# The recurrent branch's projection on the unsplit weights: one fp32 product in place of three products of split parts

## The chip, the cores and the metric

The kernel runs on the 8 cores of one Trainium2 chip. Each core computes 128 of the 1024 output rows, and there is no traffic between cores. The metric is the device time of the slowest core in microseconds (us). The kernel before takes 360.66 us, the median of 3 runs (360.37 to 361.54).

## The reference

One layer of a streaming encoder with width 1024. A layer norm of the inputs `h` is projected by `W_in`. From the projection come a gated linear recurrence (branch A, 4 heads of 128) and a sliding-window attention (branch B, 8 query heads of 64), each 512 wide. Then:

```
m = sigmoid(gate_A) * (out_a @ w_proj_a) + sigmoid(gate_B) * (out_b @ w_proj_b)   # 512 -> 1024 each
h = LayerNorm(alpha*h + m @ w_o)                                                  # 1024 -> 1024
h = LayerNorm(alpha*h + relu(h @ w_up)^2 @ w_down)                                # 1024 -> 4096 -> 1024
```

All in float32. The product that is changed is `out_a @ w_proj_a`: 128 rows by 512 by 1024 on each core.

## The kernel before, in words

**Split products.** Every big product is made in the type fp32r from parts: a matrix w is split as `w_hi = w` rounded to fp32r (ScalarE, a copy, L819) and `w_lo = w - w_hi` (VectorE, L1083), the activations likewise, and TensorE adds hi*hi, hi*lo and lo*hi in PSUM (`product`, L454 through the helper `mm`). One step of contraction (128 deep, 512 columns) is three matmuls. Small products of the recurrence and of the attention use both operands in plain fp32, without parts.

**Granules and units.** The weights are laid out in 118 granules of 128 partitions x 1024 values (512 KB). A granule holds two contraction steps of 512 columns. They are brought in in order by SyncE (`granule`, L378) into 12 slots of `w_raw`; `w_lo` has the same addresses as `w_raw` and replaces it in place. A slot's next granule may be issued once TensorE is done with the earlier one (`granule_done`). A unit is one product for one bank of PSUM. Those that matter here, with their granules:

```
gate2 30-33 | gate3 34-37 | pb0 38,39 | pb1 40,41 | pa0 42,43 | pa1 44,45 |
wo00 46,47 | wo10 48,49 | wo01 50,51 | wo11 52,53 | up0 54-57 | up1 58-61 | ...
```

`pb` is `w_proj_b`, `pa` is `w_proj_a`, the number being the half of the 1024 columns. `wo{c}{kg}` is `w_o`, column half c, contraction half kg. Granules 46 to 57 go to the slots that gate3, pb0, pb1, pa0 and pa1 leave.

**Order written by hand.** Each engine is one queue in program order; how many granules it has split by a point is given by `w_high(n)` on ScalarE and `w_low(n)` on VectorE (all granules below n that are not done yet). On VectorE the order around the change is:

```
gate(2); w_low(44); gate(3); o_gated (4 heads, needs GpSimd's orms); gated_attention(0)   # mb, needs pb0
wait act_oaT; oaT_lo; w_low(46); gated_attention(1); w_low(49)                              # needs pb1
merged(0); w_low(50); merged_low(0); merged(1); w_low(51); merged_low(1); w_low(55); LayerNorm 1 ...
```

`gate(n)` adds the bias to a gate's product; TensorE may overwrite that bank only then, so pb1 waits for `gate(3)`. `orms` is the inverse root mean square of the recurrent outputs, made by two small instructions of GpSimd (L1538, L1539). `merged(n)` needs pa{n} (L1419, L1421), `merged_low(kg)` makes the low part of the transposed merged rows `mT` (L1425).

On TensorE the order is gate3, pb0, the first granule of pb1, the four transposes of `o_gated` (L540), the second granule of pb1, pa0, the first granule of pa1, the transposes of merged half 0 (`ma`, L540), the second granule of pa1, wo00, the transposes of merged half 1, wo10, wo01, wo11, then 12 small matmuls that only keep the engine busy, then the feed-forward part (up and down units). pa0 waits for `act_oaT` and `dve_oaT` (both parts of the transposed outputs). ScalarE copies the transposed outputs to `oaT_hi`, then splits granules 46 to 51, then makes `mT_hi` for half 0.

Of the kernel before, what the change touches and what calls it, by code (L numbers as in the profile page):

```python
# [17 lines left out]
P = 128  # L18
# [6 lines left out]
HEADS = 4  # L25
QH = 8
FF = 4096
HALF = 512
# [17 lines left out]
F32 = mybir.dt.float32  # L46
F32R = mybir.dt.float32r
ALU = mybir.AluOpType
# [6 lines left out]
UNITS, BLOCKS = [], []  # L55
# [54 lines left out]
U = {name: n for n, (name, _) in enumerate(UNITS)}  # L110
# [7 lines left out]
def slot_of(g):  # L118

    if g < N_RES:  # L120
        return RING + g
    if g < N_A:
        return (g - N_RES) % RING
    return [4, 5, 6, 7, 8, 9, 10, 11, 2, 3, 0, 1][(g - N_A) % SLOTS]


def earlier_in_slot(g):
    same = [m for m in range(g) if slot_of(m) == slot_of(g)]
    return (same[-1] if same else None), len(same)
# [2 lines left out]
LAST_UNIT = {g: n for n, (_, ids) in enumerate(UNITS) for g in ids}  # L132


def build(nc, x_own, x_ext, x_prior, ln_emb_g, ln_emb_b, weights, b_gate, lb_logits, a_norm_g, sink, ln1_g, ln1_b,
          ln2_g, ln2_b, c_ident, c_tri, c_mask, c_rope, c_valid, out):
    b_gate, a_norm_g, sink = b_gate[0], a_norm_g[0], sink[0]
# [5 lines left out]
    def sb(name, shape, dt=F32, at=None):  # L143
        o = base[0] if at is None else at
        nbytes = 4 * int(np.prod(shape[1:]))
        t = nc.alloc_sbuf_tensor_at(name, shape, dt, offset=o)
        if at is None:
            base[0] = (o + nbytes + 31) // 32 * 32
        assert o + nbytes <= limit, (name, o + nbytes)
        return t  # L150


    w_hi = sb("w_hi", [P, SLOTS, GRAN], F32R)
    at_raw = base[0]
    w_raw = sb("w_raw", [P, SLOTS, GRAN])
    w_lo = sb("w_lo", [P, SLOTS, GRAN], F32R, at=at_raw)
# [16 lines left out]
    at_prior = base[0]  # L173
# [4 lines left out]
    kk = sb("kk", [P, HALF])  # L178
    eD = sb("eD", [P, HALF])
    vv = sb("vv", [P, 2, HALF])  # L180
    oaT_hi = sb("oaT_hi", [P, HEADS, P], F32R, at=at_prior)
    oaT_lo = sb("oaT_lo", [P, HEADS, P], F32R, at=at_prior + 4 * HALF)
    mb = sb("mb", [P, 2, HALF], at=at_prior + 8 * HALF)
    ma = sb("ma", [P, 2, HALF], at=at_prior + 16 * HALF)

# [86 lines left out]
    ps = ps_guard.__enter__()  # L272
# [3 lines left out]
    def sem(name):  # L276
        names[name] = nc.semaphore(name)
        return names[name].__enter__()
# [10 lines left out]
    act_whi, dve_wlo = sem("act_w_hi"), sem("dve_w_lo")  # L289

    pe_unit, pe_quarter, pe_w, pe_hT, pe_D, pe_KV = (sem(n) for n in (
        "pe_unit", "pe_quarter", "pe_granule", "pe_hT", "pe_D", "pe_KV"))
# [12 lines left out]
    act_pqT, act_prob, act_es, act_PT, act_obT, act_gate, act_o, act_oaT, act_mT, act_h1T, act_ur, act_us, act_uT = (  # L305
        sem(n) for n in ("act_pqT", "act_prob", "act_sinkexp", "act_probT", "act_obT", "act_gate", "act_o", "act_oaT",
                         "act_mT", "act_h1T", "act_relu", "act_us", "act_uT"))
# [4 lines left out]
    dve_f, dve_fk, dve_kd, dve_S, dve_gg, dve_kwin, dve_nb, dve_snk, dve_ob, dve_obT = (  # L312
        sem(n) for n in ("dve_f", "dve_k", "dve_kd", "dve_S", "dve_gg", "dve_kwin", "dve_negmax", "dve_sink", "dve_ob",
                         "dve_obT"))
    dve_gate, dve_oa, dve_oaT, dve_mb, dve_m, dve_mT, dve_h1, dve_h1T, dve_uT, dve_out = (
        sem(n) for n in ("dve_gate", "dve_oa", "dve_oaT", "dve_mb", "dve_m", "dve_mT", "dve_h1", "dve_h1T",
                         "dve_uT", "dve_out"))
    dve_wo = sem("dve_wo")

# [4 lines left out]
        eng.wait_ge(pe_unit, U[name] + 1)  # L324

    def hi_sem(g):
        return act_whi, g + 1

    def lo_sem(g):
        return dve_wlo, g + 1  # L330

    def landed(eng, g):
        eng.wait_ge(w_landed[slot_of(g)], 16 * (earlier_in_slot(g)[1] + 1))


    counted = [g for n, (_, ids) in enumerate(UNITS) for g in ids[:-1] if LAST_UNIT[g] == n]

    def granule_done(eng, g):
# [113 lines left out]
    def _(pe):  # L452
# [85 lines left out]
        def transpose4(bank, src, done, rows=P):  # L538
            for h in range(HEADS):
                last = nc.tensor.transpose(ps[0:rows, bank, P * h:P * (h + 1)], src(h), ident[:, :])  # L540
            last.then_inc(done, 1)
# [187 lines left out]
        def branch(name, hi, lo, free, after={}):  # L729
            pe.wait_ge(*free)  # L730
            product(name, ps[:, U[name] % 2, :], lambda k: (hi[:, k, :], lo[:, k, :]), 0, after=after)
# [5 lines left out]
        def transpose_merged(kg):  # L737
            pe.wait_ge(dve_m, kg + 1)
            transpose4(6 + kg, lambda h: ma[:, kg, P * h:P * (h + 1)], pe_mT)

        branch("pb0", obT_hi, obT_lo, (dve_gate, 3))
        branch("pb1", obT_hi, obT_lo, (dve_gate, 4), {0: transpose_outputs})
        pe.wait_ge(act_oaT, 1)
        pe.wait_ge(dve_oaT, 1)
        branch("pa0", oaT_hi, oaT_lo, (dve_mb, 1))
        branch("pa1", oaT_hi, oaT_lo, (dve_mb, 2), {0: lambda: transpose_merged(0)})
        for kg in range(2):
            pe.wait_ge(act_mT, kg + 1)
            pe.wait_ge(dve_mT, kg + 1)
# [64 lines left out]
    def _(act):  # L814
# [3 lines left out]
        def copy(dst, src):  # L818
            return fn(dst, src, ACT.Copy)  # L819

        def w_high(upto):

            for g in range(given[0], min(upto, NG)):
                landed(act, g)
                copy(w_hi[:, slot_of(g), :], w_raw[:, slot_of(g), :]).then_inc(act_whi, 1)
            given[0] = max(given[0], upto)

        def hT_high(i):
# [44 lines left out]
        def decays(c):  # L873
# [4 lines left out]
            fn(eD[0:rows, :], ps[0:rows, 4, :], ACT.Exp).then_inc(act_eD, 1)  # L878

        w_high(1)  # L880
        hT_high(0)
        w_high(8)
        taken("own_f", fpre[:, :])
        w_high(10)
        taken("own_i", pv[:, :])
        w_high(12)
# [129 lines left out]
        for h in range(HEADS):  # L1016
            ins = fn(o_squares[:, h, :], ps[:, 6, P * h:P * (h + 1)], ACT.Square, accum_out=osum[:, h:h + 1])
# [2 lines left out]
        gate(3)  # L1020
        w_high(46)
        act.wait_ge(pe_oaT, 1)
        copy(oaT_hi[:, :, :].rearrange("p h n -> p (h n)"), ps[:, 7, :]).then_inc(act_oaT, 1)
        w_high(52)
        for kg in range(2):
            act.wait_ge(pe_mT, kg + 1)
# [35 lines left out]
    def _(dve):  # L1062
        V = nc.vector
# [14 lines left out]
        def w_low(upto):  # L1078

            for g in range(given[0], min(upto, NG)):  # L1080
                dve.wait_ge(*hi_sem(g))
                s = slot_of(g)
                V.tensor_tensor(w_lo[:, s, :], w_raw[:, s, :], w_hi[:, s, :].bitcast(F32), ALU.subtract  # L1083
                                ).then_inc(dve_wlo, 1)
            given[0] = max(given[0], upto)

        def row_stats(i, halves, count, first=0):
# [309 lines left out]
        def gated_attention(n):  # L1397
            unit_done(dve, f"pb{n}")
            dve.wait_ge(act_gate, 4)
            V.tensor_tensor(mb[:, n, :], ps[:, U[f"pb{n}"] % 2, :], gates[:, 2 + n, :], ALU.mult).then_inc(dve_mb, 1)  # L1400
# [4 lines left out]
        for h in range(HEADS):  # L1405
            ins = V.scalar_tensor_tensor(o_gated[:, h, :], ps[:, 6, P * h:P * (h + 1)], orms[:, h:h + 1],
                                         gg[:, P * h:P * (h + 1)], ALU.mult, ALU.mult)
        ins.then_inc(dve_oa, 1)
        gated_attention(0)
        dve.wait_ge(act_oaT, 1)  # L1410
        V.tensor_tensor(oaT_lo[:, :, :].rearrange("p h n -> p (h n)"), ps[:, 7, :],
                        oaT_hi[:, :, :].rearrange("p h n -> p (h n)").bitcast(F32), ALU.subtract).then_inc(dve_oaT, 1)
        w_low(46)
        gated_attention(1)
        w_low(49)

        def merged(n):
            unit_done(dve, f"pa{n}")
# [235 lines left out]
```

## Time and profile before

| | |
|---|---|
| time, median of 3 runs | 360.66 us |
| profiled execution, its own time | 360.52 us |
| its span on core 0, the slowest | 358.5 us |
| spans of the 8 cores | 353.1 to 358.5 us |
| mean granted TensorE clock | 0.909 on core 0, up to 0.928 |
| TensorE / VectorE / ScalarE busy | 91% / 76% / 58% |
| chain that ended last, by engine | TensorE 59%, VectorE 24%, DMA 5%, ScalarE 4% |
| DMA | 73.75 MB, mean 206 GB/s |

Times in the trace are us from the start of the span. The time lies 2.0 us above the span. A matmul's record is longer than the distance to the next one, because matmuls overlap; what one costs in a stream is the distance from start to start. `PEclk` is the granted TensorE clock as a share of full speed (2.4 GHz). The stretch of the change is 206 to 235 us; the feed-forward part runs from 248 us to the end.

### The profile page before, as it was taken

The page shows a single profiled execution, that of the slowest core. Times are in us where ns is not written, and L with a number is a line of the kernel's source. Part 1 is how long each engine was busy: PE and PEld are TensorE (multiplying, and loading weights), DVE is VectorE, ACT ScalarE, POOL GpSimd, SP SyncE. Part 2 cuts the span into 40 slices and gives each one's busy share as a digit, 9 for nine tenths or more (in the row PEclk, how much of TensorE's full clock was granted, in tenths as well). Part 3 has the DMA queues.
Part 4 walks back from the last instruction along what each step waited for, and adds up shares of the span by engine and source line. Part 5 has one row for each costly group of instructions (what it writes and reads, how often), then busy time and mean ns, then how long its engine had stood idle before and what let it go on. Part 6 is the DMA issues. An engine that isn't in the chain of part 4 may idle for free.

```text
span 358.5 us, 4384 instructions; the slowest of 8 cores (353.1 to 358.5 us)
## 1 busy us (share of the span) xinstructions
PE 327.7 (91%) x1649; PEld 265.5 (74%) x1649; DVE 273.1 (76%) x366; ACT 209.6 (58%) x279; POOL 31.5 (9%) x44
## 2 busy tenths in 40 slices
PE   2698999989979999999999979798999999999991
PEld 2486558768868787878788867586788888888881
DVE  1789679998981858885617897786897778769675
ACT  1465766646740567546517978270869659757730
POOL 1010007900010001000000050001000000000001
PEclk9788999989998999999999987897988889889897
DMA  7998640735326100044999996786699999999901
GB/s 164 357 341 245 209 125 3 205 117 177 87 94 177 59 0 2 0 118 102 316 297 321 316 303 204 202 265 198 191 299 325 324 338 319 324 346 340 346 14 59
DMA packets 22628, 73.75 MB, mean 206 GB/s; under 512 B 4048, under 2 KB 4432, under 8 KB 22480
## 3 DMA queue, kind: packets, MB, share of 16 engines
q1 hardware_dynamic: 22608, 73.48, 65.7%
q8 instruction: 13, 0.21, 0.3%
q14 instruction: 7, 0.06, 0.1%
HBM read 72.39 MB, written 1.05 MB: 205 GB/s over the span
## 4 chain that ended last, share of the span: by engine, by line
PE 59%; DVE 24%; DMA 5%; ACT 4%; issue 3%; SPq 2%; POOL 1%; POOLq 0%; DVEq 0%; ACTq 0%
PE ps L454 55%; DVE w_lo L1083 8%; DMA w_raw<-in_weights 5%; PE ps L540 2%; ACT w_hi L819 2%; DVE xb L1096 1%; SPq L378 1%; DVE hT_lo L1120 1%; DVE stats L1089 1%; PE ps L534 1%; DVE log_lo L1150 1%; DVE X L1252 1%; DVE X L1251 1%; POOL rstd L1539 1%; DVE eD L1158 1%
## 5 line engine op out<-in xcount | busy, mean ns | idle before, releaser
L1083 DVE TENSOR_TENSOR w_lo<-w_raw,w_hi 128x1024 fp32r<-128x1024 f32 x118 | 137.9, 1224 | 6.0 <-ACT w_hi L819 5.9
L819 ACT ACTIVATE w_hi<-w_raw 128x1024 fp32r<-128x1024 f32 x118 | 116.5, 1051 | 25.1 <-DMA w_raw<-in_weights 24.9
L454 PE MATMUL ps<-w_hi,hT_hi 128*128 128x512 f32 (+2 forms) x280 | 114.8, 410 | 5.8 <-DVE w_lo L1083 2.3
L454 PE MATMUL ps<-w_lo,hT_hi 128*128 128x512 f32 (+2 forms) x280 | 112.3, 401 | 0.0
L454 PE MATMUL ps<-w_hi,hT_lo 128*128 128x512 f32 (+2 forms) x280 | 112.0, 400 | 0.0
L454 PEld LDWEIGHTS ps<-w_hi,hT_hi 128*128 128x128 f32 (+1 forms) x280 | 54.2, 194 | 21.9 <-issue 7.1
L454 PEld LDWEIGHTS ps<-w_hi,hT_lo 128*128 128x128 f32 (+1 forms) x280 | 54.2, 194 | 13.0 <-issue 0.3
L454 PEld LDWEIGHTS ps<-w_lo,hT_hi 128*128 128x128 f32 (+1 forms) x280 | 53.9, 193 | 11.5 <-issue 0.3
L454 PE MATMUL ps<-w_hi,uT_hi 128*128 128x512 f32 (+1 forms) x68 | 28.1, 413 | 0.0
L454 PE MATMUL ps<-w_lo,uT_hi 128*128 128x512 f32 (+1 forms) x68 | 27.3, 402 | 0.0
L454 PE MATMUL ps<-w_hi,uT_lo 128*128 128x512 f32 (+1 forms) x68 | 27.3, 402 | 0.0
L1538 POOL TENSOR_SCALAR rstd<-mv 128x1 f32<-128x1 f32 x11 | 4.7, 424 | 230.2 <-DVE mv L1463 136.4
L819 ACT ACTIVATE hT_hi<-ps 128x1024 fp32r<-128x1024 f32 (+2 forms) x13 | 10.7, 826 | 17.8 <-PE ps L762 10.8
L1130 DVE TENSOR_TENSOR sg<-sg,omlrow 128x512 f32<-128x512 f32 (+1 forms) x8 | 5.5, 685 | 17.7 <-ACT sg L849 17.7
L849 ACT ACTIVATE sg<-ps 128x512 f32<-128x512 f32 (+1 forms) x8 | 4.7, 594 | 21.5 <-PE ps L454 21.5
L1039 ACT ACTIVATE ur<-ps 128x512 f32<-128x512 f32 x8 | 4.8, 598 | 20.6 <-PE ps L454 20.6
L1501 DVE TENSOR_TENSOR uT_lo<-ps,uT_hi 128x512 fp32r<-128x512 f32 x8 | 5.5, 690 | 14.3 <-ACT uT_hi L819 14.3
L454 PEld LDWEIGHTS ps<-w_hi,uT_lo 128*128 128x128 f32 x68 | 14.0, 206 | 2.6
L454 PEld LDWEIGHTS ps<-w_hi,uT_hi 128*128 128x128 f32 x68 | 14.1, 207 | 2.3
L454 PEld LDWEIGHTS ps<-w_lo,uT_hi 128*128 128x128 f32 x68 | 14.1, 207 | 2.3
L1096 DVE SCALAR_TENSOR_TENSOR xb<-xb,mv,lng 128x1024 f32<-128x1024 f32 x8 | 10.7, 1344 | 4.7 <-POOL rstd L1539 4.7
L1120 DVE TENSOR_TENSOR hT_lo<-ps,hT_hi 128x1024 fp32r<-128x1024 f32 x8 | 9.7, 1218 | 4.4 <-ACT hT_hi L819 4.3
(215 smaller groups left out, 404.5 us busy)
## 6 DMA issues: line engine op xcount, KB each, us to landing
w_raw<-in_weights SPq DMA_DIRECT2D x118, 512.0 KB, 6.8
xb<-in_x_prior SPq DMA_DIRECT2D x7, 512.0 KB, 7.5
gates<-in_b_gate SPq DMA_DIRECT2D x1, 1024.0 KB, 6.3
lng<-in_ln_g SPq DMA_DIRECT2D x2, 512.0 KB, 8.7
lnb<-in_ln_b SPq DMA_DIRECT2D x2, 512.0 KB, 9.8
xb<-in_x_own SPq DMA_DIRECT2D x2, 256.0 KB, 3.7
lng<-in_ln_emb_g SPq DMA_DIRECT2D x1, 512.0 KB, 8.1
lnb<-in_ln_emb_b SPq DMA_DIRECT2D x1, 512.0 KB, 8.9
```

Source lines behind the costliest of these rows:

```text
L378: sp.dma_start(w_raw[:, slot_of(g), :], weights[g]).then_inc(w_landed[slot_of(g)], 16)
L454: return nc.tensor.matmul(o, lhsT, rhs, start=start, stop=stop, skip_group_check=True)
L540: last = nc.tensor.transpose(ps[0:rows, bank, P * h:P * (h + 1)], src(h), ident[:, :])
L819: return fn(dst, src, ACT.Copy)
L849: fn(sg[0:rows, :], ps[0:rows, U[name] % 2, :], ACT.Sigmoid).then_inc(act_unit, 1)
L1039: fn(ur[:, b % 2, :], ps[:, b % 2, :], ACT.Relu).then_inc(act_ur, 1)
L1083: V.tensor_tensor(w_lo[:, s, :], w_raw[:, s, :], w_hi[:, s, :].bitcast(F32), ALU.subtract).then_inc(dve_wlo, 1)
L1096: link(V.scalar_tensor_tensor(tile, tile, mv[:, i % 2, 0:1], g, ALU.subtract, ALU.mult))
L1120: V.tensor_tensor(hT_lo[:, s, :, :].rearrange("p k n -> p (k n)"), ps[:, 2:4, :].rearrange("p b n -> p (b n)"), hT_hi[:, s, :, :].rearrang ...
L1130: link(V.tensor_tensor(sg[0:rows, :], sg[0:rows, :], omlrow[0:rows, :], ALU.mult))
L1501: V.tensor_tensor(uT_lo[:, b % 2, :, :].rearrange("p k n -> p (k n)"), ps[:, 6 + b % 2, :], uT_hi[:, b % 2, :, :].rearrange("p k n -> p (k ...
L1538: link(G.tensor_scalar(dst, src, scale, eps, ALU.mult, ALU.add))
```

## The change

The granules of `w_proj_a` (42 to 45) are no longer split. TensorE multiplies them as loaded, in plain fp32, with one plain fp32 copy `oaT` of the transposed outputs: one matmul instruction where there were three. ScalarE's four copies `w_hi`, VectorE's four subtractions `w_lo` and the subtraction `oaT_lo` are left out, and the counts that the other granules are waited for by are shifted. On VectorE `w_low(49)` becomes `w_low(47)`, so that granules 47 and 48 are split after `merged(0)`, by the `w_low(50)` there.

```diff
+RAW = [g for name in ("pa0", "pa1") for g in UNITS[U[name]][1]]
...
-    oaT_hi = sb("oaT_hi", [P, HEADS, P], F32R, at=at_prior)
-    oaT_lo = sb("oaT_lo", [P, HEADS, P], F32R, at=at_prior + 4 * HALF)
+    oaT = sb("oaT", [P, HEADS, P], at=at_prior)
...
     def hi_sem(g):
-        return act_whi, g + 1
+        return act_whi, g + 1 - sum(m < g for m in RAW)
...
+        def raw_branch(name, free, between=lambda: None):
+
+            pe.wait_ge(*free)
+            u = U[name]
+            ids = UNITS[u][1]
+            for at, g in enumerate(ids):
+                landed(pe, g)
+                for k in range(2):
+                    ins = mm(ps[:, u % 2, :], oaT[:, 2 * at + k, :], w_raw[:, slot_of(g), HALF * k:HALF * (k + 1)],
+                             at == k == 0, at == k == 1)
+                if at == 0:
+                    ins.then_inc(pe_w, 1)
+                    between()
+            ins.then_inc(pe_unit, 1)
...
         pe.wait_ge(act_oaT, 1)
-        pe.wait_ge(dve_oaT, 1)
-        branch("pa0", oaT_hi, oaT_lo, (dve_mb, 1))
-        branch("pa1", oaT_hi, oaT_lo, (dve_mb, 2), {0: lambda: transpose_merged(0)})
+        raw_branch("pa0", (dve_mb, 1))
+        raw_branch("pa1", (dve_mb, 2), lambda: transpose_merged(0))
...
             for g in range(given[0], min(upto, NG)):
-                landed(act, g)
-                copy(w_hi[:, slot_of(g), :], w_raw[:, slot_of(g), :]).then_inc(act_whi, 1)
+                if g not in RAW:
+                    landed(act, g)
+                    copy(w_hi[:, slot_of(g), :], w_raw[:, slot_of(g), :]).then_inc(act_whi, 1)
...
-        copy(oaT_hi[:, :, :].rearrange("p h n -> p (h n)"), ps[:, 7, :]).then_inc(act_oaT, 1)
+        copy(oaT[:, :, :].rearrange("p h n -> p (h n)"), ps[:, 7, :]).then_inc(act_oaT, 1)
...
             for g in range(given[0], min(upto, NG)):
-                dve.wait_ge(*hi_sem(g))
-                s = slot_of(g)
-                V.tensor_tensor(w_lo[:, s, :], w_raw[:, s, :], w_hi[:, s, :].bitcast(F32), ALU.subtract
-                                ).then_inc(dve_wlo, 1)
+                if g not in RAW:
+                    dve.wait_ge(*hi_sem(g))
+                    s = slot_of(g)
+                    V.tensor_tensor(w_lo[:, s, :], w_raw[:, s, :], w_hi[:, s, :].bitcast(F32), ALU.subtract
+                                    ).then_inc(dve_wlo, 1)
...
-        dve.wait_ge(act_oaT, 1)
-        V.tensor_tensor(oaT_lo[:, :, :].rearrange("p h n -> p (h n)"), ps[:, 7, :],
-                        oaT_hi[:, :, :].rearrange("p h n -> p (h n)").bitcast(F32), ALU.subtract).then_inc(dve_oaT, 1)
         w_low(46)
         gated_attention(1)
-        w_low(49)
+        w_low(47)
```

`lo_sem` changes as `hi_sem` does, and the semaphore `dve_oaT` is gone.

## Rows read from the trace of the kernel before

**Rows 1.** Chain that ended last, in order of time, core 0: start, length, what

```profile
236.89 2.35 DVE w_lo L1083 x2
...
244.31 0.49 POOL rstd L1538
...
269.83 11.99 PE ps L454 x48
```

**Rows 2.** Timeline of all engines, core 0, 206 to 235 us: start, length, engine

```profile
206.32 6.89 DVE L1083 TENSOR_TENSOR w_lo<-w_raw,w_hi 128x1024 fp32r<-128x1024 f32 x6
...
209.49 3.78 POOL L1538 TENSOR_SCALAR orms<-osum 128x4 f32<-128x4 f32 x1 [55.00 <-ACT o_squares L1017]
...
213.87 0.68 PE L454 MATMUL ps<-w_hi,obT_hi 128*128 128x512 f32 x1 [2.17 <-DVE gates L1366]
...
214.40 1.13 DVE L1406 SCALAR_TENSOR_TENSOR o_gated<-ps,orms,gg 128x128 f32<-128x128 f32 x4 [0.58 <-POOL orms L1539]
...
217.57 0.60 ACT L819 ACTIVATE oaT_hi<-ps 128x512 fp32r<-128x512 f32 x1 [1.20 <-PE ps L540]
...
218.21 0.69 DVE L1411 TENSOR_TENSOR oaT_lo<-ps,oaT_hi 128x512 fp32r<-128x512 f32 x1 [2.09 <-ACT oaT_hi L819]
...
219.00 0.52 PE L454 MATMUL ps<-w_hi,oaT_hi 128*128 128x512 f32 x1
...
225.09 0.68 DVE L1419 TENSOR_TENSOR ma<-ps,gates 128x512 f32<-128x512 f32 x1
...
226.55 0.66 PE L540 MATMUL ps<-ident,ma 128*128 128x128 f32 x4 [2.56 <-DVE ma L1421]
...
228.99 0.63 PE L454 MATMUL ps<-w_hi,mT_hi 128*128 128x512 f32 x1
...
232.75 0.60 PE L540 MATMUL ps<-ident,ma 128*128 128x128 f32 x4
...
234.02 0.69 DVE L1425 TENSOR_TENSOR mT_lo<-ps,mT_hi 128x512 fp32r<-128x512 f32 x1 [2.23 <-ACT mT_hi L819]
```

**Rows 3.** Timeline of TensorE, core 0: neighbouring matmuls of pb1, and of pa0

```profile
215.20 0.63 PE L454 MATMUL ps<-w_hi,obT_hi 128*128 128x512 f32 x1
...
215.63 0.63 PE L454 MATMUL ps<-w_lo,obT_hi 128*128 128x512 f32 x1
...
219.35 0.43 PE L454 MATMUL ps<-w_lo,oaT_hi 128*128 128x512 f32 x1
...
219.61 0.43 PE L454 MATMUL ps<-w_hi,oaT_lo 128*128 128x512 f32 x1
```

**Rows 4.** Windows of core 0: stretch, length, busy of five engines, PEclk, DMA, GB/s

```profile
209.20:211.40 2.20, 2.20 (x10) 1.71 (x8) 2.20 (x3) 2.10 (x4) 1.91 (x1) 0.81 1.14 324
...
214.00:217.00 3.00, 3.00 (x9) 2.32 (x10) 1.72 (x5) 2.37 (x3) 0.36 (x1) 0.51 0.72 281
...
219.00:222.00 3.00, 3.00 (x13) 2.51 (x13) 3.00 (x4) 3.00 (x5) 0.00 (x0) 0.81 0.58 139
...
247.00:254.00 7.00, 5.37 (x18) 4.03 (x17) 4.19 (x7) 3.13 (x6) 0.00 (x0) 0.66 0.35 118
...
262.00:282.00 20.00, 20.00 (x85) 16.58 (x85) 17.03 (x16) 13.13 (x18) 0.00 (x0) 0.85 1.01 327
```

**Rows 5.** Timeline of TensorE, core 0, around a plain fp32 matmul of 512 columns

```profile
153.50 1.02 PE L454 MATMUL ps<-vmb,probmT 128*128 128x512 f32 x2
154.45 1.15 PE L454 MATMUL ps<-vwin,probT 128*64 128x64 f32 x32
```

**Rows 6.** Groups by line and shape, TensorE's matmuls, then its weight loads

```profile
L454 PE MATMUL ps<-vmb,probmT 128*128 128x512 f32 x2 | 1.0, 590 | 0.0
...
L454 PEld LDWEIGHTS ps<-w_hi,hT_hi 128*128 128x128 f32 x264 | 52.7, 199 | 20.0 <-issue 6.9 <-DVE w_lo L1083 2.9
...
L454 PEld LDWEIGHTS ps<-vmb,probmT 128*128 128x128 f32 x2 | 0.4, 188 | 0.1
```

**Rows 7.** Waits from 254 to 345 us, the longest: in total, times, longest

```profile
ACT ur L1039 <- PE ps L454: 20.6, 8, 3.8
```

More of the change, by code:

```diff
@@ L314, in build @@
                          "dve_obT"))
-    dve_gate, dve_oa, dve_oaT, dve_mb, dve_m, dve_mT, dve_h1, dve_h1T, dve_uT, dve_out = (
-        sem(n) for n in ("dve_gate", "dve_oa", "dve_oaT", "dve_mb", "dve_m", "dve_mT", "dve_h1", "dve_h1T",
+    dve_gate, dve_oa, dve_mb, dve_m, dve_mT, dve_h1, dve_h1T, dve_uT, dve_out = (
+        sem(n) for n in ("dve_gate", "dve_oa", "dve_mb", "dve_m", "dve_mT", "dve_h1", "dve_h1T",
                          "dve_uT", "dve_out"))
@@ L326, in hi_sem @@
     def hi_sem(g):
-        return act_whi, g + 1
+        return act_whi, g + 1 - sum(m < g for m in RAW)
     def lo_sem(g):
-        return dve_wlo, g + 1
+        return dve_wlo, g + 1 - sum(m < g for m in RAW)
     def landed(eng, g):
```

## The prediction

> **What bounds the kernel now.** I read the page first, and of it the chain that ended last: TensorE holds most of it and VectorE comes second. Then I read that chain in order of time. Outside the middle it is TensorE, in the feed-forward part without a break: a stretch of 48 matmuls takes 11.99 us, 0.25 us each [rows 1]. Between about 202 and 245 us it is mostly VectorE. The timeline of that stretch, where all the changed instructions lie, shows why. VectorE is given six subtractions `w_lo` in a row after gate(2), granules 38 to 43, 6.89 us, 1.148 us each, and they end at 213.21 [rows 2]. gate(3) stands behind them, and pb1 waits for gate(3): TensorE idles 2.17 us, from 211.70 to 213.87 [rows 2]. The same stream delays `o_gated`, which starts at 214.40, 1.19 us after it ends, because GpSimd's first instruction for `orms`, started at 209.49, lasts 3.78 us and ends with the stream [rows 2], where one of its kind for the layer norm lasts 0.49 us [rows 1]. The second stall is at merged(0): it begins at 225.09, behind `w_lo` of granules 46 to 48, and the transposes of `ma` start at 226.55 after 2.56 us of idle TensorE [rows 2]. So in this stretch it is VectorE's queue that sets the time, and TensorE pays for each stall again: from 214 to 217 us, right after the first, the windows show a granted clock of 0.51, near its lower level of 1.2 GHz, against 0.81 before it and again from 219 to 222 [rows 4]. Neighbouring matmuls start 0.43 us apart at the one and 0.26 us at the other [rows 3].
>
> **The sum, step by step.** Everything up to 206.32 is unchanged.
>
> *gate(3) and pb1.* Granules 42 and 43 fall out of the first stream, so four subtractions are left: 206.32 + 4 x 1.148 = 210.91, 2.30 earlier. From the stream's end to pb1's first matmul it was 213.87 - 213.21 = 0.66 us [rows 2], so pb1 can start at 211.57. pb0's last matmul ends at 211.70. The idle is gone, and with it, I take it, the fall of the clock behind it; I go on with the 0.26 us of the 0.81 clock [rows 3, 4]. Half of pb1 is 6 x 0.26 = 1.56, to 213.2.
>
> *orms and o_gated.* With the same 1.19 us behind the stream's end `o_gated` starts at 212.1 and lasts 1.13 [rows 2], to 213.25. The transposes start there, 0.60 as at 232.75 [rows 2], to 213.85, and the second half of pb1 ends at 215.4. ScalarE's copy of `oaT` started 1.09 us after the `o_gated` transposes at the low clock and takes 0.60 [rows 2], so it is there by 215.0 at the latest, and mb(0) by 213.9: pa0 starts at 215.4, where it started at 219.00 [rows 2]. `oaT_lo`, 0.69 at 218.21 [rows 2], is gone; it was the last thing that pa0 waited for.
>
> GpSimd's wait can be read with a rule. The row shows a small instruction of GpSimd held for 3.78 us while VectorE subtracts two SBUF tensors without a pause. The Trainium skill (GPSIMD Engine Reference, Specifications) says that GpSimd shares its SBUF interfaces with VectorE and contends with VectorE instructions that have two SBUF inputs; the trace agrees. By the rule `orms` is freed when the stream ends, as in the sum. Were the 3.78 us GpSimd's own time instead, `o_gated` would stay at 214.4, pb1's second half would end at about 216.6, and 1.2 us of the gain would be lost.
>
> *pa0 in plain fp32.* The nearest row is the one plain fp32 matmul of the same shape in the trace: it leaves two records and the next matmul starts 0.95 us after it [rows 5]. The old step of contraction was 3 x 0.26 = 0.78. If the new one takes four times one fp32r matmul, it is 1.04 at 0.81, in line with the 0.95 at a higher clock; I take 1.05, so pa0 costs 4 x 1.05 = 4.2 where it cost 3.1. From below, 0.9 at full clock (two records at about 0.45): 3.6. From above, both weight loads and both records in full and nothing overlapped: 2 x (0.19 + 0.59) = 1.56 [rows 6], 6.2. The overlapped value is the nearer, because the row at 153.50 ran so. pa0 ends at 219.6.
>
> A rule speaks against the change here. The rows show the weight load of a plain fp32 operand at 188 ns and that of an fp32r operand at 199 [rows 6], no dearer. The Trainium skill (TensorE: Matmul & The Clock Gate, Weight-path perf modes) says that fast weight load is on only where the type is not FP32. Here both kinds show the same load, so by this trace nothing changes; if the loads did stand exposed, it would be the 1.56 us above.
>
> *merged(0) to wo00.* 0.2 us for the semaphore, then merged(0) starts at 219.8 and TensorE can transpose 226.55 - 225.09 = 1.46 us later [rows 2], at 221.25. TensorE is then at the end of pa1's first granule (219.6 + 2.1 = 221.7), so the second stall goes too, and pa1 ends at 221.7 + 0.6 + 2.1 = 224.4. But VectorE now owes three subtractions, 47 to 49, after merged(0), where it owed one: 221.25 + 3 x 1.148 = 224.7, and `mT_lo` of half 0 with 0.69 ends at 225.4. wo00 waits for it; TensorE idles 1.0 us. wo00 starts at 225.4 where it started at 228.99 [rows 2]: 3.6 us earlier. This is the new critical step: VectorE's order, not the fp32 matmul, which has 1.0 us to spare on pa1. pa0's length counts fully, pa1's not at all.
>
> *wo00 and behind.* wo00 took 232.75 - 228.99 = 3.76 us, as it began in the low clock that the second stall left; at 0.26 it is 12 x 0.26 = 3.1. So `mT_lo` of half 1 starts 3.6 + 0.6 = 4.2 us before 234.02 [rows 2]. From there VectorE is the chain again (two of its `w_lo` at 236.89 [rows 1]) and moves as a block: granules 51 to 54, the two halves of `res`, the statistics. merged(1) and granule 50, between 225.4 and 228, end before the transposes of half 1.
>
> *ScalarE.* Four copies `w_hi` less, taken at nothing: ScalarE waits for PE here (1.20 us before `oaT_hi` [rows 2]). The other way round, it now starts granules 46 to 51 at about 215. They go to the slots of gate3 and pb0, which TensorE leaves by 211.7 as before; at 327 GB/s [rows 4] a granule of 512 KB takes 1.6 us, and ScalarE needs the last of them only at about 220.
>
> *DMA.* The later granules are issued as slots come free, so 52 to 65 move forward with TensorE, into a stretch with room: DMA was busy 0.58 from 219 to 222 and 0.35 from 247 to 254 [rows 4]. In the feed-forward part it is at 1.01 with 327 GB/s [rows 4], close to a limit, but the longest wait there is ScalarE's for TensorE, 20.6 us in eight pieces [rows 7], none for a landing; so this part keeps its length and starts 4.2 us earlier.
>
> The sum: 4.2 us off the span of 358.5 and off that execution's time of 360.52, so 356.3. That execution lies 0.14 below the median of 360.66; the prediction is 356.4. Own range of this case: 3.6 for pa0 and wo00 at full clock give 5.2 us, and a step of 1.25 (pa0 5.0) gives 3.4: 355.4 to 357.3.
>
> **The rivals.**
>
> *A. Part of it is not realised (gain 1.1 to 3.4).* Exposed loads at 1.56 a step: pa0 and pa1 are 6.2 each, wo00 waits for TensorE at 215.4 + 12.5 + 0.6 = 228.5, a gain of 0.5, plus 0.6 for the clock: 1.1 us, 359.5. `orms` not freed gives 4.2 - 1.2 = 3.0, 357.7. The clock falling in wo00 all the same, since 1.0 us of idle is left in front of it, takes the 0.6 back: 357.0. For: no row shows a stream of plain fp32 matmuls this wide. Against: the one there is overlaps.
>
> *B. The gain is given back in the feed-forward part.* DMA at 1.01 and a clock of 0.85 [rows 4]. If the eight cores, with two stalls fewer, are granted 0.01 less there, some 96 us become 1.1 us longer: 357.5; 0.03 less gives 359.8. If landings come late, ScalarE shows waits for DMA there. Against: nothing in that part changes.
>
> *C. Slower.* TensorE is at the lower clock through pa0, pa1 and wo00. A step is then 4 x 0.43 = 1.71 us, pa1 ends at 215.4 + 13.7 + 0.6 = 229.7, wo00 takes 12 x 0.43 = 5.2, and `mT_lo` comes at 229.7 + 5.2 + 1.3 = 236.2: 2.2 us late, 362.8. It decides at about 1.7 us a step; below, the result is no slower. For: the clock has been at 0.51 in this very stretch. Against: it fell only behind idle, and the idle is gone.
>
> **How the numbers follow.** The forecast 0.62, A 0.17, B 0.12 (half of it within 0.3%, that is 1.1 us, about what a measurement of this kernel can tell from no change), C 0.06, and 0.03 for more than 5.2 us. Faster by over 0.3%: 0.62 + 0.17 + 0.06 + 0.03 = 0.88, less 0.02 for A's far end: 0.86. Within: 0.06 + 0.02 = 0.08. Slower: 0.06. The range goes from 354.9, a little beyond the full-clock case, to 359.0, which takes in A but for its far end and half of B.
>
> **What the profile after would show.** pb1's first matmul at about 211.6 without idle; `o_gated` at 212.1; pa0 as 8 records from 215.4, 1.05 us a pair; merged(0) at 219.8; three `w_lo` behind it and about 1 us of idle TensorE before wo00 at 225.4; the feed-forward part 4.2 us earlier. Wrong if a pair of records costs over 1.3 us, if GpSimd's first instruction does not shorten to about 1.5 us, or if the span from up0 to the end grows.

## The result and the profile after

The changed kernel takes 357.59 us (median of 20 runs) against 361.03 us for the kernel before, measured beside it: ratio 0.9907, 95% interval 0.9881 to 0.9933, that is 3.4 us faster (2.4 to 4.3). 356.4 had been forecast, with 355.4 to 357.3 for the likeliest case: the time lies 0.3 us above that, inside the whole range of 354.9 to 359.0. Against the kernel before, 3.4 us is the near edge of the 3.4 to 5.2 us of that case, so the time alone does not tell it from rival A; the trace has to.

Core 0 of the trace after, all engines. Its gate(2) addition stands at 206.56, in the trace before at 205.72, so 0.84 us has to be taken off before a time is compared with rows 2.

```profile
206.56 0.68 DVE L1384 TENSOR_TENSOR gates<-ps,gates 128x512 f32<-128x512 f32 x1
...
207.16 4.62 DVE L1101 TENSOR_TENSOR w_lo<-w_raw,w_hi 128x1024 fp32r<-128x1024 f32 x4
...
210.33 1.51 POOL L1553 TENSOR_SCALAR orms<-osum 128x4 f32<-128x4 f32 x1 [56.65 <-ACT o_squares L1034]
...
212.43 0.55 PE L456 MATMUL ps<-w_hi,obT_hi 128*128 128x512 f32 x1
212.97 1.12 DVE L1424 SCALAR_TENSOR_TENSOR o_gated<-ps,orms,gg 128x128 f32<-128x128 f32 x4 [0.59 <-POOL orms L1554]
...
216.31 6.47 PE L456 MATMUL ps<-w_raw,oaT 128*128 128x512 f32 x12
216.51 0.69 DVE L1418 TENSOR_TENSOR mb<-ps,gates 128x512 f32<-128x512 f32 x1 [1.82 <-PE ps L456]
...
220.71 0.69 DVE L1434 TENSOR_TENSOR ma<-ps,gates 128x512 f32<-128x512 f32 x1 [2.38 <-PE ps L456]
...
222.05 3.49 DVE L1101 TENSOR_TENSOR w_lo<-w_raw,w_hi 128x1024 fp32r<-128x1024 f32 x3
222.60 0.70 PE L542 MATMUL ps<-ident,ma 128*128 128x128 f32 x4
...
226.24 0.47 PE L456 MATMUL ps<-w_hi,mT_hi 128*128 128x512 f32 x1 [0.83 <-issue]
...
229.05 0.60 PE L542 MATMUL ps<-ident,ma 128*128 128x128 f32 x4
...
230.32 0.69 DVE L1440 TENSOR_TENSOR mT_lo<-ps,mT_hi 128x512 fp32r<-128x512 f32 x1 [1.72 <-ACT mT_hi L835]
```

The stream of `w_lo` has four members, not six; pb1 follows pb0 with no wait in its row, where it had 2.17 us [rows 2]; GpSimd's first instruction takes 1.51 us, not 3.78, and ends with the stream again. The six plain fp32 matmuls of pa0 and of pa1's first granule leave 12 records and take 222.60 - 216.31 = 6.29 us, 1.05 each. The transposes of `ma` no longer wait either (2.56 us in rows 2). Three subtractions then stand between merged(0) and `mT_lo`, and TensorE idles 0.83 us for it.

Windows of core 0 after, the same five columns of engines, then PEclk, DMA share and GB/s:

```profile
214.84:217.84 3.00, 3.00 (x10) 1.87 (x9) 1.33 (x2) 2.90 (x4) 0.00 (x0) 0.81 0.95 295
219.84:222.84 3.00, 3.00 (x8) 1.26 (x7) 2.09 (x3) 1.37 (x2) 0.00 (x0) 0.81 0.88 257
226.30:229.00 2.70, 2.70 (x12) 2.22 (x13) 2.26 (x3) 0.00 (x0) 0.00 (x0) 1.00 0.50 185
...
262.84:282.84 20.00, 20.00 (x84) 16.66 (x83) 15.02 (x15) 13.79 (x18) 0.00 (x0) 0.86 1.01 311
```

The first stretch stood at 0.51 before [rows 4]; with the idle gone the clock stays at 0.81. wo00 runs at full clock, 1.00 in the third.

**A measure with less noise.** Cores differ by several us in when they reach gate(2), with the same instructions. So I use the stretch on VectorE from gate(2)'s addition to `mT_lo` of half 1, and the longer one to the first `hT_lo` of the layer norm, each as the mean of the eight cores. Before they are 28.11 and 41.20 us, after 23.93 and 37.02: the stretch is 4.18 us shorter. In some executions the cores of one die have a lower granted clock and the time is some per cent longer; times are compared only between executions without that, and where these were too few no time is given.

### The profile page after: what moved, and what is told of

Same layout as the page of the kernel before. It is cut to its first block, busy times and chain, and to the rows that moved or that the text cites. A ratio compares the mean times of both kernels' runs of the same rounds, so it can differ in the third digit from the quotient of the medians.

```text
span 357.8 us, 4358 instructions; the slowest of 8 cores (351.4 to 357.8 us)
## 1 busy us (share of the span) xinstructions
PE 327.5 (92%) x1641; PEld 263.2 (74%) x1641; DVE 267.8 (75%) x361; ACT 205.3 (57%) x275; POOL 28.5 (8%) x44
## 3 DMA queue, kind: packets, MB, share of 16 engines
HBM read 72.39 MB, written 1.05 MB: 205 GB/s over the span
## 4 chain that ended last, share of the span: by engine, by line
PE 55%; DVE 24%; DMA 6%; ACT 5%; issue 4%; SPq 3%; POOL 1%; POOLq 0%; DVEq 0%; ACTq 0%
PE ps L456 52%; DMA w_raw<-in_weights 6%; DVE w_lo L1101 5%; SPq L380 2%; DVE xb L1114 2%; PE ps L542 2%; ACT w_hi L835 2%; DVE hT_lo L1138 2%; DVE stats L1107 1%; DVE fl L1155 1%; DVE kk L1162 1%; DVE sg L1148 1%; DVE xb L1115 1%; DVE X L1270 1%; DVE log_lo L1168 1%
## 5 line engine op out<-in xcount | busy, mean ns | idle before, releaser
L1101 DVE TENSOR_TENSOR w_lo<-w_raw,w_hi 128x1024 fp32r<-128x1024 f32 x114 | 133.4, 1226 | 8.6 <-ACT w_hi L835 8.6
L835 ACT ACTIVATE w_hi<-w_raw 128x1024 fp32r<-128x1024 f32 x114 | 112.3, 1051 | 25.9 <-DMA w_raw<-in_weights 25.8
L456 PEld LDWEIGHTS ps<-w_lo,hT_hi 128*128 128x128 f32 (+1 forms) x280 | 54.8, 196 | 11.4
L1553 POOL TENSOR_SCALAR rstd<-mv 128x1 f32<-128x1 f32 x11 | 3.8, 345 | 231.7 <-DVE mv L1478 134.7
L536 PE MATMUL ps<-ident,xb 128*128 128x128 f32 x72 | 10.6, 291 | 5.1 <-DVE xb L1210 4.5
```

Source lines behind the costliest of these rows:

```text
L456: return nc.tensor.matmul(o, lhsT, rhs, start=start, stop=stop, skip_group_check=True)
L536: last = nc.tensor.transpose(ps[:, 2 + k // 4, P * (k % 4):P * (k % 4 + 1)], xb[:, i % 3, P * k:P * (k + 1)], ident[:, :])
```

## The experiments

They ran on three other chips of the same kind, whose granted clock is higher (0.97 in the mean over a span, against 0.92 in the first traces); each was timed in turn with the kernel before on its own chip. The ratio goes by the times, the stretches by one trace of each kernel. No ratio is given for the kernel before traced here and for three of the variants; the stretches of those three agree within 0.05 us from core to core.

| kernel | time ratio to before (95%) | stretch to `mT_lo` 1 | to first `hT_lo` |
|---|---|---|---|
| before, first traces | 1 | 28.11 | 41.20 |
| changed, first traces | 0.9907 (0.9881 to 0.9933) | 23.93 | 37.02 |
| before, traced here | 1 | 27.29 | 40.35 |
| changed, here | 0.9842 (0.9802 to 0.9882) | 22.74 | 35.80 |
| all split work kept, `w_low(49)` | 0.9904 (0.9869 to 0.9940) | 24.61 | 37.67 |
| split of 42, 43 kept | 0.9930 (0.9903 to 0.9956) | 25.93 | 39.00 |
| split of 44, 45 kept | 0.9811 (0.9778 to 0.9845) | 22.73 | 35.79 |
| three fp32r products | 0.9840 (0.9800 to 0.9881) | 23.21 | 36.28 |
| the same, TensorE kept busy | | 22.03 | 35.09 |
| changed, `w_low(49)` | 0.9808 (0.9767 to 0.9850) | 21.38 | 34.45 |
| changed, `w_low(49)`, `w_low(52)` | 0.9737 (0.9704 to 0.9770) | 21.39 | 33.33 |
| the same, three fp32r products | | 21.36 | 33.28 |
| the same, fp32, 46 split early | | 20.81 | 32.74 |
| before, `w_low(42)` ahead of gate(3) | 0.9957 (0.9930 to 0.9983) | 25.84 | 38.91 |

### The changed kernel again

No edit.

> The changed kernel once more, as the measure for the three beside it. Theory V (the gain is VectorE's queue between gate(2) and wo00): the stretch from gate(2)'s addition to mT_lo of half 1 on VectorE is 23.9 us on the mean of the 8 cores (28.1 before), and the time is 3.4 to 4.2 us below the kernel before. Rival R (less to do on ScalarE and VectorE over all, wherever it stood): makes no other forecast for this run.

22.74 us on every core (22.72 to 22.75), below the 23.9 that I wrote down: I had carried over the number of the first chip, while an fp32 step costs 0.86 us at full clock and 1.05 at 0.81. Over the four steps of pa0 that is 0.8 of the 1.2 us, and pb1 is 0.3 us shorter too. In time it is 5.6 us below the kernel before (4.2 to 7.1), where 3.4 to 4.2 had been written down.

### The kernel before, traced here

No edit.

> The kernel before, for its trace on the chip of these runs, whose granted clock is higher (0.97 against 0.92 in the first traces). Theory V: the stretch from gate(2) to mT_lo of half 1 is set by VectorE and by the low clock behind the two stalls, which are both here too, so it is only a little below the 28.1 us of the first trace, 27 to 28; the changed kernel's 22.7 then saves 4.5 to 5 us here, more than on the first chip by the shorter fp32 steps (0.86 against 1.05 us). Rival (the stretch scales with the clock): 26.5 us.

27.29 on the mean of the cores, but from 25.72 to 28.29: where the clock did not fall behind a stall, the stretch is short. The change saves 4.55 us of it here, 0.37 more than in the first traces. That is about what the steps give, as an estimate: the fp32 product makes pa0 longer by 4 x (0.86 - 0.69) = 0.7 us here and by 4 x (1.05 - 0.79) = 1.0 us there. The mean is in the range that theory V gave, and that it does not scale with the clock is seen from core 7, with a mean clock of 0.961 and 28.27 us. The time goes by the slowest core: against the four cores with 28.20 to 28.29 us the change saves 5.5 us, close to the 5.6 us of the time. That this is why the time moved by more than the mean of the stretch is likely, not shown.

### The split work kept, and one pair of granules kept at a time

```diff
 # all four kept (on ScalarE too; hi_sem / lo_sem as in the kernel before; raw_branch waits for lo_sem)
-                if g not in RAW:
...
-                    V.tensor_tensor(w_lo[:, s, :], w_raw[:, s, :], w_hi[:, s, :].bitcast(F32), ALU.subtract
...
+                V.tensor_tensor(w_hi[:, s, :] if g in RAW else w_lo[:, s, :], w_raw[:, s, :],
+                                w_hi[:, s, :].bitcast(F32), ALU.subtract).then_inc(dve_wlo, 1)
...
-        w_low(47)
+        w_low(49)
 # one pair kept: the test is "g not in SKIP", SKIP being RAW without the pair; w_low(47) stays
```

> The fp32 product stays, but the four copies and the four subtractions of granules 42 to 45 are made all the same, in place in w_hi so that w_raw stays whole, and w_low(49) is back; only oaT_lo is out. The product waits for its granules' subtractions. Theory V: gate(3) stands behind six subtractions again, pb1 starts where it did before, pa0 at about the old place and 4.2 us long; merged(0) is then bound by pa0, not by VectorE, so the stretch is 26 to 27 us and about 1.5 us of gain is left. Rival P (fp32 on TensorE is itself the gain: one instruction for three, fewer waits): the stretch stays at 24 us and the time at that of the changed kernel.

> As the changed kernel, but granules 42 and 43 are copied and subtracted all the same (in place in w_hi), at their old place ahead of gate(3). Theory V: two subtractions, 2.3 us, come back where pb1, orms and o_gated wait for them; pb1 starts 2.3 us later, the idle and the low clock behind it return, and with them nearly all of the gain goes: stretch 27 to 27.7 us, time within 1.2 us of the kernel before. Rival R (the amount of work counts, not its place): half of the split work is back, so half of the gain goes, stretch about 26 us.

> As the changed kernel, but granules 44 and 45 are copied and subtracted all the same (in place in w_hi), at their old place behind mb(0). Theory V: there VectorE idles 1.8 to 2.1 us for pb1 and 2.4 us for pa0, so the same 2.3 us of work cost nothing: stretch 23.9 us, time as the changed kernel within 0.3 us. Rival R: half of the gain goes, stretch about 26 us, as in the run with the first pair.

The two runs with one pair kept are the sharpest of the comparisons. The same amount of work, two subtractions, costs 3.2 us of stretch ahead of gate(3) (25.93 against 22.74) and nothing behind mb(0) (22.73). In time the one kernel is at 0.9930, the other at 0.9811. It is the place, not the amount of work. The 3.2 us have two parts: on cores 1 and 5 the clock stayed up behind the stall and the stretch is 25.01 us, 2.3 more than without the pair, the length of the two subtractions; on the other six it fell and the stretch is 26.2 to 26.3, which puts the low clock at 1.2 to 1.3 us. VectorE with granules 42 and 43 kept, core 3:

```profile
208.56 4.62 DVE L1104 TENSOR_TENSOR w_lo<-w_raw,w_hi 128x1024 fp32r<-128x1024 f32 x4
213.09 2.35 DVE L1104 TENSOR_TENSOR w_hi<-w_raw,w_hi 128x1024 fp32r<-128x1024 f32 x2
215.37 0.69 DVE L1387 TENSOR_TENSOR gates<-ps,gates 128x512 f32<-128x512 f32 x1
```

and TensorE on the same core, back in its first stall:

```profile
216.10 0.66 PE L457 MATMUL ps<-w_hi,obT_hi 128*128 128x512 f32 x1 [2.47 <-DVE gates L1387]
```

With granules 44 and 45 kept, core 1, the two fill what was idle:

```profile
213.88 1.13 DVE L1427 SCALAR_TENSOR_TENSOR o_gated<-ps,orms,gg 128x128 f32<-128x128 f32 x4 [0.58 <-POOL orms L1557]
214.92 0.68 DVE L1421 TENSOR_TENSOR mb<-ps,gates 128x512 f32<-128x512 f32 x1
215.52 2.35 DVE L1104 TENSOR_TENSOR w_hi<-w_raw,w_hi 128x1024 fp32r<-128x1024 f32 x2
217.79 0.68 DVE L1421 TENSOR_TENSOR mb<-ps,gates 128x512 f32<-128x512 f32 x1
218.39 1.22 DVE L1104 TENSOR_TENSOR w_lo<-w_raw,w_hi 128x1024 fp32r<-128x1024 f32 x1
220.57 0.69 DVE L1437 TENSOR_TENSOR ma<-ps,gates 128x512 f32<-128x512 f32 x1 [0.97 <-PE ps L457]
```

Two misses in size. The first pair left 1.4 us of the 4.6 standing (I had said nearly all would go). And the kernel that keeps all four was forecast at 26 to 27 us with 1.5 us of gain left; it has 24.61 and 3.4 us (0.9904). Its stretch is even shorter than that of the kernel that keeps two, 25.93, though in time the two are not apart. It has `w_low(49)`, which a run below shows to be worth 1.4 us in the changed kernel: more work in a better order. That pointed to the next runs.

The second miss also shows a part of the gain that I had not counted. With all four subtractions made, pb1 starts where it does in the kernel before, 8.15 us behind gate(2), after an idle of 2.5 us, and yet the stretch is 2.7 us shorter than 27.29, more than half of the 4.55. What is gone from VectorE is `oaT_lo` and the wait for ScalarE's copy ahead of it. In the kernel before (first trace, core 0) granules 44 and 45 stand behind both, and 46 to 48 behind them, ahead of merged(0):

```profile
218.81 2.35 DVE L1083 TENSOR_TENSOR w_lo<-w_raw,w_hi 128x1024 fp32r<-128x1024 f32 x2
...
221.68 3.48 DVE L1083 TENSOR_TENSOR w_lo<-w_raw,w_hi 128x1024 fp32r<-128x1024 f32 x3
```

With all four kept, core 0, the subtractions of 44 and 45 follow mb(0) at once:

```profile
213.29 0.54 PE L456 MATMUL ps<-w_hi,obT_hi 128*128 128x512 f32 x1 [2.47 <-DVE gates L1382]
...
215.46 2.35 DVE L1099 TENSOR_TENSOR w_hi<-w_raw,w_hi 128x1024 fp32r<-128x1024 f32 x2
...
222.40 0.68 DVE L1432 TENSOR_TENSOR ma<-ps,gates 128x512 f32<-128x512 f32 x1
...
223.87 0.66 PE L542 MATMUL ps<-ident,ma 128*128 128x128 f32 x4 [0.37 <-DVE ma L1434]
```

merged(0) starts 17.26 us behind gate(2) here (222.40 - 205.14) and 16.59 on core 1, against 18.06 to 19.35 in the kernel before traced on these chips; the second stall is 0.4 to 1.0 us where it was 3.1, and the clock does not fall behind it. No run leaves out `oaT_lo` alone, so this is read from the traces and not shown by itself. By them the gain is VectorE's queue in two places: the subtractions ahead of gate(3), and the wait with `oaT_lo` ahead of merged(0). Rival P, the fp32 product itself, had this stretch at that of the changed kernel; it is 1.9 us longer. Nor can P explain the difference between the two pairs, as the fp32 product is in both, and three fp32r products in its place, below, take no more than it does.

### Three products in place of the fp32 one, and TensorE kept busy

```diff
-                    ins = mm(ps[:, u % 2, :], oaT[:, 2 * at + k, :], w_raw[:, slot_of(g), HALF * k:HALF * (k + 1)],
-                             at == k == 0, at == k == 1)
+                    for part in range(3):
+                        ins = mm(ps[:, u % 2, :], oaT[:, 2 * at + k, :], w_hi[:, slot_of(g), HALF * k:HALF * (k + 1)],
+                                 at == k == part == 0, at == k == 1 and part == 2)
 # oaT is of type fp32r; in the second kernel also, behind pa1:
+        warm(8)
```

Granules 42 to 45 are not split here, so the three products read what an earlier granule left in `w_hi`: the right product, low parts included, is left out, and only times can be taken from these kernels.

> As the changed kernel (no split work for granules 42 to 45), but TensorE makes three fp32r products a step instead of one plain fp32 product, from what lies in w_hi and from one rounded copy of the outputs; this leaves the recurrent branch's projection wrong in value. It prices the fp32 product. Theory V: a step falls from 1.05 to 0.79 us, pa0 ends 1.05 us earlier, VectorE's chain behind merged(0) moves by all of it and pa1 by nothing more: stretch 22.9 us, 1.0 us faster than the changed kernel. Rival (fp32 costs nothing, TensorE has slack): no difference.

> The run with three products, plus 8 small matmuls of the identity on TensorE between pa1 and wo00, where it idled 2.0 us (results nobody reads; values wrong as there). Theory: three products gained nothing because the longer idle let the granted clock fall, so wo00's first 8 matmuls stood 0.43 us apart instead of 0.23; with the engine kept busy wo00 runs at 0.23 and the stretch is 22.0 us instead of 23.2, 0.7 below the changed kernel's 22.7. Rival (the clock falls for another reason): the stretch stays at 23.2.

A miss at first, 23.21 us where 22.9 had been forecast from the first chip's 23.9: longer than the changed kernel's 22.74, not shorter. The shorter pa0 brought `mT_lo` of half 0 0.7 us earlier (17.14 us behind gate(2) against 17.85; 4 steps of 0.86 against 0.69), yet that of half 1 came 0.5 us later in the mean. The time is that of the changed kernel, 0.9840 against 0.9842, each by the kernel before on its own chip. TensorE around wo00 with three products, core 3, and the window of it:

```profile
225.76 0.57 PE L456 MATMUL ps<-w_hi,mT_hi 128*128 128x512 f32 x1 [2.01 <-issue]
226.13 0.63 PE L456 MATMUL ps<-w_lo,mT_hi 128*128 128x512 f32 x1
...
230.18 0.60 PE L542 MATMUL ps<-ident,ma 128*128 128x128 f32 x4
```

```profile
226.10:229.40 3.30, 3.30 (x9) 2.60 (x8) 1.99 (x3) 0.00 (x0) 0.00 (x0) 0.50 0.48 194
```

TensorE has less to do, idles 2.01 us instead of 1.68, and is granted 0.50, its lower level of 1.2 GHz; wo00 takes 4.4 us instead of 2.8. So it is on six cores (stretch 23.6); on the other two the clock stayed up behind the same idle, and there it is 22.02 and 22.03. With eight small matmuls in the gap it is 22.01 to 22.04 on all eight, and the window at wo00 shows full clock, core 3:

```profile
220.37 1.95 PE L456 MATMUL ps<-ident 128*128 128x128 f32 x16
222.54 0.47 PE L456 MATMUL ps<-w_hi,mT_hi 128*128 128x512 f32 x1 [0.23 <-issue]
...
225.37 0.60 PE L542 MATMUL ps<-ident,ma 128*128 128x128 f32 x4
```

```profile
223.00:226.00 3.00, 3.00 (x17) 2.50 (x16) 1.86 (x3) 0.00 (x0) 0.00 (x0) 1.00 0.77 214
```

22.0 had been forecast. So the fp32 product has a price, 0.7 us on pa0, and it buys it back: it keeps TensorE working through a gap that it has anyway.

### VectorE's order behind mb(1)

```diff
         gated_attention(1)
-        w_low(47)
+        w_low(49)
 # second kernel, also:
         merged(1)
-        w_low(51)
+        w_low(52)
         merged_low(1)
```

> The changed kernel with w_low(49) in place of w_low(47), as in the kernel before: granules 47 and 48 are split ahead of merged(0). Theory V: they take 2.3 us, VectorE idles 2.4 us there for pa0, so merged(0) does not move; mT_lo of half 0 comes 2.3 us earlier, but TensorE is then the bound, since pa1 ends only 0.8 us before wo00's present start: stretch 23.1 us, 0.8 us faster than the changed kernel. Rival (merged(0) is pushed back, the reason for w_low(47)): stretch 24 to 25 us.

> As the run with w_low(49), and w_low(52) in place of w_low(51), so that granule 51 too is split before mT_lo of half 1, in the 1.7 us that VectorE idles for mT_hi. Theory V: mT_lo of half 1 as in the run with w_low(49), but three subtractions instead of four behind it, so the layer norm starts 1.1 us earlier still: from gate(2) to the first hT_lo 35.0 us (36.9 in the changed kernel), 1.9 us faster than the changed kernel, unless wo11 on TensorE is late, then 1.5. Rival (TensorE is the bound from pa1 on): no more than 0.8 us.

`w_low(49)` gives 1.36 us of stretch, more than the 0.8 (its time, at 0.9808, is not clear of the changed kernel's 0.9842), because the fp32 steps are shorter here and TensorE had 1.68 us to spare in front of wo00, not 0.83. merged(0) does move, but by 0.56 us only (13.68 us behind gate(2) against 13.12). `w_low(52)` gives 1.12 more behind the stretch (1.1 forecast). VectorE of the second kernel, core 6:

```profile
217.65 3.48 DVE L1101 TENSOR_TENSOR w_lo<-w_raw,w_hi 128x1024 fp32r<-128x1024 f32 x3
221.06 0.69 DVE L1434 TENSOR_TENSOR ma<-ps,gates 128x512 f32<-128x512 f32 x1
221.77 0.69 DVE L1436 TENSOR_TENSOR ma<-ma,mb 128x512 f32<-128x512 f32 x1
222.38 1.22 DVE L1101 TENSOR_TENSOR w_lo<-w_raw,w_hi 128x1024 fp32r<-128x1024 f32 x1
223.84 0.69 DVE L1440 TENSOR_TENSOR mT_lo<-ps,mT_hi 128x512 fp32r<-128x512 f32 x1 [0.24 <-ACT mT_hi L835]
224.94 0.69 DVE L1434 TENSOR_TENSOR ma<-ps,gates 128x512 f32<-128x512 f32 x1 [0.40 <-PE ps L456]
...
226.27 2.35 DVE L1101 TENSOR_TENSOR w_lo<-w_raw,w_hi 128x1024 fp32r<-128x1024 f32 x2
228.76 0.69 DVE L1440 TENSOR_TENSOR mT_lo<-ps,mT_hi 128x512 fp32r<-128x512 f32 x1
```

From mb(1) to `mT_lo` of half 1 VectorE idles 0.64 us in all. This version is at 0.9737 of the kernel before (0.9704 to 0.9770), clearly faster than the changed kernel (0.9802 to 0.9882).

### Two more steps on that version

```diff
 # first kernel: the three products of above, nothing else
 # second kernel: ScalarE, and VectorE
         gate(3)
-        w_high(46)
+        w_high(47)
         act.wait_ge(pe_oaT, 1)
...
-        w_low(46)
+        w_low(47)
         gated_attention(1)
```

> The version with w_low(49) and w_low(52), but with three fp32r products a step in place of the fp32 product, as in the run before (values of that projection wrong). Theory V: there VectorE is full from mb(1) to the layer norm and TensorE waits for it, so 0.17 us a step less on TensorE moves at most what TensorE holds up, the 0.4 us before merged(1): from gate(2) to the first hT_lo 33.0 us against 33.3. Rival (the fp32 product is on the path once VectorE's queue is unloaded): 0.17 x 8 = 1.4 us less.

> The version with w_low(49) and w_low(52), plus granule 46 split ahead of mb(1): ScalarE copies it before the transposed outputs, VectorE subtracts in the 1.5 us for which it idles for pb1. Theory V: merged(0) comes 0.6 us earlier, then pa0 is its bound, and all behind it moves by that: from gate(2) to the first hT_lo 32.7 us against 33.3, 0.6 us faster than that version. Rival: ScalarE's copy delays oaT and pa0 by up to 1 us.

Three products change next to nothing here either, 33.28 against 33.33, where 33.0 had been forecast: pa0 ends earlier and its transposes wait 1.43 us for merged(0), which stands in VectorE's queue. Splitting granule 46 in the idle ahead of mb(1) gives the 0.6 us that were forecast, 32.74; VectorE on core 3:

```profile
216.01 1.21 DVE L1101 TENSOR_TENSOR w_lo<-w_raw,w_hi 128x1024 fp32r<-128x1024 f32 x1
217.63 0.69 DVE L1418 TENSOR_TENSOR mb<-ps,gates 128x512 f32<-128x512 f32 x1 [0.41 <-PE ps L456]
```

It has the shortest stretch of all, 3.1 us below the changed kernel to the first `hT_lo`; for its time no ratio is given.

### The kernel before, reordered

```diff
         gate(2)
-        w_low(44)
+        w_low(42)
         gate(3)
...
         gated_attention(0)
+        w_low(44)
         dve.wait_ge(act_oaT, 1)
```

> The kernel before, all products split as there; only VectorE's order is changed: w_low(42) instead of w_low(44) ahead of gate(3), and granules 42 and 43 are split behind mb(0), in the 2.1 us for which VectorE idled for the transposed outputs. Theory V: gate(3), pb1 and o_gated come 2.3 us earlier, merged(0) about 1.8 us earlier, since VectorE is full between: stretch 26.3 us, 1.8 us faster than the kernel before, without any fp32. Rival R (only less work helps): as the kernel before.

0.9957 in time, 1.5 us faster (0.6 to 2.5; 1.8 had been forecast), and a stretch of 25.84 against 27.29: a third of the change's gain by moving two lines of VectorE's program, with all products split as before. Ahead of merged(0) VectorE has no idle any more. Whether the other two thirds need less work on it is open: no run moved granules 47 and 48 behind merged(0) with all products split. TensorE on core 7 still waits there:

```profile
226.83 1.12 PE L540 MATMUL ps<-ident,ma 128*128 128x128 f32 x4 [3.07 <-DVE ma L1422]
```

## Why the prediction was right, point by point

- **gate(3) and pb1.** Forecast 211.57 for pb1; 212.43 - 0.84 = 211.59. That the clock would then not fall was right: 0.81 from 214.84 to 217.84.
- **orms and o_gated.** Forecast 212.1; 212.97 - 0.84 = 212.13. GpSimd's first instruction shortened to 1.51 us, so of the two readings of the 3.78 us the one by contention holds; it started 3.17 us after the stream's start in both traces. The Trainium skill's sentence on it (GPSIMD Engine Reference, Specifications) agrees with both traces: 3.78 us under six subtractions and 1.51 under four, with the same work, each ending with the stream. The sum for the other reading was off in rival A: `o_gated` at 214.4 with 1.13 and transposes of 0.60 ends at 216.1, and half of pb1 behind it at 217.7, not 216.6, so 2.3 us and not 1.2 would have been lost.
- **pa0.** Start forecast 215.4, was 215.47; a step 1.05, was 1.05 at 0.81 and 0.86 at full clock. The exposed weight loads of 1.56 did not come. The rule that fast weight load is on only where the type is not FP32 (the Trainium skill, TensorE: Matmul & The Clock Gate, Weight-path perf modes) shows no cost here: the 1.05 at 0.81 is 4 x 0.26, and the 0.86 at full clock a little under 4 x 0.23, the spacing of fp32r matmuls at either clock.
- **merged(0) to wo00.** Forecast 219.8 and 225.4; 219.87 and 225.40. The idle ahead of wo00 was 0.83, not 1.0. That the second stall goes was right; of its cause the prediction had only half. It named `oaT_lo` as the last thing that pa0 waited for, but the run with all four subtractions kept shows that leaving it out, with its wait, also frees VectorE ahead of merged(0).
- **wo00.** The one term that was mis-sized on this core: I took 12 x 0.26 = 3.1, it took 229.05 - 226.24 = 2.81 at full clock. So core 0 gained 4.54 us where I had 4.2. On the mean of the cores it was 4.18.
- **DMA and the feed-forward part.** ScalarE's longest wait there is still one for TensorE's products, in the last fence of this section. On the slowest cores rival B is not seen: the rest from the first `hT_lo` takes 111.37 before (core 0) and 111.00 after (core 5). But its mean over the cores went from 108.8 to 110.4, which is one of the signs that the prediction gave for being wrong, and the granted clock from 250 to 345 us, in the mean of the cores, from 0.90 to 0.88, which is the form that rival B gave it. Against it: the traced execution after took 359.84 us, 2.2 above the median, and its cores' spans are 354.7 in the mean, where those of the 20 executions are 352.5; the trace before has 356.3. On the other chips the same instructions took 103.8 to 106.0 from one kernel to the next (in the traces whose cores all have a mean clock of 0.95 or more), the shortest in the version with the shortest timed stretch. A giving back of one to two us is neither shown nor excluded.
- **The sum.** The stretch confirms the 4.2 us; the time moved by 3.4 us (2.4 to 4.3), and by 5.6 (4.2 to 7.1) on the other chip. The 4.2 lies inside both intervals. The rest may be noise of which core is slowest: the slowest core after reached gate(2) at 209.74, the slowest before at 205.72, and nothing ahead of gate(2) was changed. Of the 1.2 us between 356.4 and 357.59, 0.4 is the kernel before, which took 361.03 beside it and not 360.66, and 0.8 is the smaller gain. That the mean of the cores, 4.18, meets the 4.2 so closely is in part chance: on core 0, for which the sum was made, it was 4.54.

What I did not see: "pa0's length counts fully" is right as far as wo00's start, but not to the end, as the run with three products showed. I took `w_low(47)` as given; it costs 1.4 us on the other chips. And the part of `oaT_lo` ahead of merged(0) was in none of my terms by itself.

The waits of core 0 after, ScalarE's longest in the feed-forward part (the sum in us, the count, the longest):

```profile
ACT ur L1056 <- PE ps L456: 20.7, 8, 3.8
```

## What to carry to other kernels

In a queue written by hand, look at what stands ahead of the instruction that another engine waits for: 2.3 us of subtractions cost 3.2 us in one place and nothing 3 us later. A short instruction that waits for another engine holds up all that stands behind it: `oaT_lo` and its wait were, by the traces, the main part of a gain of 2.7 us. When an engine in such a chain is relieved, walk its order again, since the slack has moved: here re-placing three subtractions took 2.5 us more from the stretch to the first `hT_lo`, beside the 4.55 of the change, and a fourth 0.6. And before shortening work on an engine that waits anyway, ask what it does in the gap: a longer idle can lower TensorE's clock and take back what was saved.

## What the runs showed of the hardware

- A plain fp32 matmul of 128 x 512 costs about four times one fp32r matmul in a stream: 1.05 us at a granted clock of 0.81, 0.86 at full, against 0.26 and 0.23 for fp32r; so one fp32 product is 1.33 and 1.25 times three fp32r ones. It spares a copy on ScalarE and a subtraction on VectorE for each granule.
- TensorE's granted clock stayed up behind idles of 0.83, 1.43 and 1.68 us; behind 2.01 us it fell to 0.50 on six of eight cores. At the two stalls of the kernel before it fell at all sixteen places of the first trace (idles of 2.0 to 3.1 us) and at ten of sixteen in the later one (2.5 and 3.1 us).
- A small GpSimd instruction is held for as long as VectorE subtracts two SBUF tensors back to back: 3.78 us under six subtractions and 1.51 us under four for the same work, each ending with the stream.
